# Attention softmax: each batch's division and probability copy moved ahead of the next batch's work, with fewer filler matmuls

## The chip, the cores and the metric

The kernel runs on one core of a Trainium2 chip. The metric is the device time of one execution in microseconds (us): the median over several runs. A profiled execution gives the trace; its time and its span (first to last instruction) are shown below.

## The reference

Two transformer blocks on 256 tokens of width 1024, all in float32. The parts that matter here are the two attentions:

```
# first block, MLA: 8 heads, queries in blocks of 128, chunk mask
s = (einsum(q_nope, k_nope) + einsum(q_rope, k_rope)) * ATTN_SCALE   # 128 queries x up to 256 keys
s = where(k_chunk <= q_chunk, s, -inf)
p = softmax(s)
o = einsum(p, v);  x = x + o @ wo
# second block, cross attention: 4 heads of 256, 256 memory tokens, no mask
s = einsum(q, k) * 256 ** -0.5;  p = softmax(s);  o = einsum(p, v);  x = x + o @ wo
```

Around them stand a pooling mixer, two mixtures of 32 experts (w_gate, w_up, w_down of every expert are read), a state-space and mLSTM mixer, and a convolutional feed-forward network.

## The kernel before

Each engine has its own instruction stream, written out by hand; they meet only at semaphores, and each engine runs its stream strictly in the written order. Weights come through a ring of six slots of 2 MB ("slabs") in one order: 96 slabs of the first expert layer, 7 of MLA, 96 of the second expert layer, then mixer, cross attention and feed-forward. The DMA of a slab waits until TensorE has finished the slab six before it (`slabs_done`, waited for at L546 and L528).

An attention is worked through in batches of one block of 128 queries and four heads. MLA has four batches (b = 0 to 3); batches 0 and 2 see 128 keys, 1 and 3 see 256. Cross attention has two, of 256 keys. For a batch b:

- TensorE (PE) computes the scores (L958 and L959 in MLA, L1197 in cross) into PSUM banks 2, 3 or 4, 5 and signals `att_sc`.
- VectorE (DVE) in `less_max` scales and masks them into `score` (L1813, or L1810 without a mask), takes the row maximum (L1814) and negates it (L1815, signals `att_sub`).
- ScalarE (ACT) in `exps` does the exponentials with their sums (L1396, one per head, signals `att_exp`).
- DVE in `divide` takes the reciprocal of the sums (L1821) and multiplies (L1822, signals `att_p`).
- PE transposes the probabilities into PSUM banks 6 and 7 (L867, `att_pt`); ACT copies them to `pT` in SBUF (L1408, `att_ptc`); PE multiplies by the values (L969 or L1209, `att_o`); ACT copies the result out (L1437 or L1554, `att_oc`).
- After the last batch PE runs the output projection (L982 in MLA, L1008 in cross), which waits for the last `att_oc`.

PE's stream is: scores(0), then for each b: scores(b+1), filler, transposes(b), values(b). Filler is `keep_busy` (L649): matmuls of constants into a bank that nobody reads. Each written fp32 matmul is two instructions in the profile, so 12 fillers show as x24; a transpose is one.

`score` and the small softmax tensors have two buffers. `less_max(b+1)` and `exps(b+1)` stand ahead of `divide(b)` and of the copy of batch b in the DVE and ACT streams of before.

Of the kernel before, what the change touches and what calls it, by code (L numbers as in the profile page):

```python
# [27 lines left out]
TT = T // P  # L28
# [222 lines left out]
MLA_BATCHES = HEADS // HB * TT  # L251


def key_tiles(batch):

    return batch % TT + 1 if batch < MLA_BATCHES else TT
# [46 lines left out]
def program(nc, a, out):  # L303
    with ExitStack() as ctx:
# [50 lines left out]
        def slab(n):  # L355
            return ring[:, n % RING, :]
# [266 lines left out]
        def _(pe):  # L623
            def slab_wait(n):
                pe.wait_ge(slab_loaded[n % RING], slab_bytes_due(n))

            def turn_norm(name):
                pe.wait_ge(s["norm_xn"], TT * (SCALED.index(name) + 1))
                turn(XN)
# [16 lines left out]
            def keep_busy(bank, n):  # L646

                for _ in range(n):
                    pe.matmul(PS[:, bank, 0:P], ones, ident, start=True, stop=True)  # L649
# [197 lines left out]
            def attend(first, batches, scores, values, busy):  # L847


                def score_mm(b):  # L850
                    if b >= 2:
                        pe.wait_ge(s["att_sub"], first + b - 1)
                    scores(b, 2 + 2 * (b % 2)).then_inc(s["att_sc"], 1)

                score_mm(0)
                for b in range(batches):
                    if b + 1 < batches:
                        score_mm(b + 1)
                    if first + b >= 1:
                        pe.wait_ge(s["att_ptc"], first + b)  # L860
                    keep_busy(6, busy)
                    pe.wait_ge(s["att_p"], first + b + 1)
                    kts = key_tiles(first + b)
                    for h in range(HB):
                        for kt in range(kts):
                            at = (h % 2 * TT + kt) * P
                            mm = pe.transpose(PS[:, 6 + h // 2, at:at + P], score[b % 2][:, h, kt * P:(kt + 1) * P], ident)  # L867
                    mm.then_inc(s["att_pt"], 1)
                    pe.wait_ge(s["att_ptc"], first + b + 1)
                    values(b).then_inc(s["att_o"], 1)  # L870

            def mla():
# [97 lines left out]
                                           start=(kt == 0), stop=(kt == qt))  # L970
                    return mm

                attend(0, MLA_BATCHES, scores, values, 12)
                keep_busy(6, 4)
                pe.wait_ge(s["att_oc"], MLA_BATCHES)
                for half in range(2):
# [190 lines left out]
            def cross():  # L1167
                def feature_half(n, x, half):

                    slab_wait(n)  # L1170
                    w = slab(n).rearrange("p (k n) -> p k n", k=KD)
                    for f in range(4):
                        for k in range(KD):
                            mm = pe.matmul(PS[:, 2 * half + f // 2, f % 2 * T:(f % 2 + 1) * T], w[:, k, f * P:(f + 1) * P], x[:, k, :], start=(k == 0), stop=(k == KD - 1))  # L1174
                    mm.then_inc(s["slabs_done"], 1)

                keep_busy(7, 16)
                turn_norm("cross")
                keep_busy(3, 3)
                hT_wait("cross")  # L1180
                feature_half(CROSS0, hT, 0)
                turn_norm("mem")
                feature_half(CROSS0 + 1, hT, 1)
                hT_wait("mem")
                for half in range(2):
                    pe.wait_ge(s["xq_act"], 2 * half + 2)
                    feature_half(CROSS0 + 2 + half, hmT, half)
                for half in range(2):
                    token_slab(CROSS0 + 4 + half, hmT, 4 + 2 * half)
                pe.wait_ge(s["xk_act"], 4)  # L1190

                def scores(b, bank):
                    if b == 1:
                        pe.wait_ge(s["v_dve"], 2 * TT + 1)
                    for h in range(XH):
                        for c in range(2):
                            mm = pe.matmul(PS[:, bank + h // 2, h % 2 * T:(h % 2 + 1) * T], qxT[:, 2 * h + c, b * P:(b + 1) * P], kxT[:, 2 * h + c, :],  # L1197
                                           start=(c == 0), stop=(c == 1))
                    return mm

                def values(b):
                    if b:
                        pe.wait_ge(s["att_oc"], MLA_BATCHES + b)
                    for h in range(XH):
                        for c in range(2):
                            at = (h % 2 * 2 + c) * P
                            d = (2 * h + c) * P
                            for kt in range(TT):
                                mm = pe.matmul(PS[:, h // 2, at:at + P], vx[:, kt, d:d + P], pT[:, h, kt, :], start=(kt == 0), stop=(kt == TT - 1))  # L1209
                    return mm  # L1210

                attend(MLA_BATCHES, TT, scores, values, 14)
                keep_busy(6, 4)
                pe.wait_ge(s["att_oc"], MLA_BATCHES + TT)
                for half in range(2):
                    token_slab(CROSS0 + 6 + half, oxT, 2 + 2 * half)
# [49 lines left out]
        def _(act):  # L1266
# [122 lines left out]
            def attend(first, batches, out_copy):  # L1389

                def exps(b):
                    nk = P * key_tiles(first + b)
                    act.wait_ge(s["att_sub"], first + b + 1)
                    v = score[b % 2][:, :, 0:nk]
                    for h in range(HB):
                        last = act.activation(v[:, h, :], v[:, h, :], ACT.Exp, bias=sm_less[b % 2][:, h:h + 1],  # L1396
                                              accum_out=sm_sum[b % 2][:, h:h + 1])
                    last.then_inc(s["att_exp"], 1)

                exps(0)  # L1400
                for b in range(batches):
                    if b + 1 < batches:
                        exps(b + 1)
                    kts = key_tiles(first + b)
                    act.wait_ge(s["att_pt"], first + b + 1)
                    if first + b >= 1:
                        act.wait_ge(s["att_o"], first + b)
                    act.activation(pT[:, :, 0:kts, :], PS[:, 6:8, :].rearrange("p b (h k n) -> p (b h) k n", h=2, k=TT)[:, :, 0:kts, :], ACT.Copy)\  # L1408
                       .then_inc(s["att_ptc"], 1)
                    act.wait_ge(s["att_o"], first + b + 1)  # L1410
                    out_copy(b).then_inc(s["att_oc"], 1)

# [160 lines left out]
        def _(dve):  # L1573
            steps = [0]

            def step(ins):

                steps[0] += 1
                ins.then_inc(s["dve_step"], 1)
                dve.wait_ge(s["dve_step"], steps[0])  # L1580
# [218 lines left out]
            def attend(first, batches, scale, mask):  # L1799

                def less_max(b):
                    nk = P * key_tiles(first + b)
                    v = score[b % 2][:, :, 0:nk]
                    bank = 2 + 2 * (b % 2)
                    ps = PS[:, bank:bank + 2, :].rearrange("p b (h n) -> p (b h) n", h=2)[:, :, 0:nk]
                    dve.wait_ge(s["att_sc"], first + b + 1)
                    if b >= 2:
                        dve.wait_ge(s["att_pt"], first + b - 1)
                    if mask is None:
                        step(dve.tensor_scalar(v, ps, scale, None, ALU.mult))  # L1810
                    else:
                        m = mask[:, b % TT:b % TT + 1, 0:nk].to_broadcast([P, HB, nk])
                        step(dve.scalar_tensor_tensor(v, ps, scale, m, ALU.mult, ALU.add))  # L1813
                    step(dve.tensor_reduce(sm_max, v, AX.X, ALU.max))  # L1814
                    dve.tensor_scalar(sm_less[b % 2], sm_max, -1.0, None, ALU.mult).then_inc(s["att_sub"], 1)  # L1815

                def divide(b):
                    nk = P * key_tiles(first + b)
                    v = score[b % 2][:, :, 0:nk]
                    dve.wait_ge(s["att_exp"], first + b + 1)  # L1820
                    step(dve.reciprocal(sm_inv[b % 2], sm_sum[b % 2]))  # L1821
                    dve.tensor_tensor(v, v, sm_inv[b % 2][:, :, None].to_broadcast([P, HB, nk]), ALU.mult).then_inc(s["att_p"], 1)  # L1822

                less_max(0)
                for b in range(batches):
                    if b + 1 < batches:
                        less_max(b + 1)
                    divide(b)

            def rotate(o, x, c, sn):  # L1830

# [451 lines left out]
```

## Time and profile before

| | before |
|---|---|
| median of 3 runs | 1804.64 us (1804.29 to 1807.39) |
| profiled execution | 1804.14 us |
| its span | 1802.2 us |
| PE busy | 1676.7 us (93%) |
| DVE / ACT / POOL busy | 452.6 / 229.9 / 94.0 us |
| MLA attention in the profiled span | from about 595 to 636.7 us |
| cross attention | from about 1503.4 to 1530.7 us |

Busy shares say little here: PE's busy time includes filler. What counts is what each stage waits for last. A timeline row reads: start, duration, engine, line, operation, output<-inputs, shape and count, and in brackets the idle time of the engine before it and what ended that.

### The profile page before, as it was taken

What the parts mean: (1) busy time and instruction counts of PE and PEld (TensorE: products, weight loads), DVE (VectorE), ACT (ScalarE), POOL (GpSimd) and SP (SyncE); (2) the same over time, 40 slices, a digit from 0 to 9 for tenths busy, and PEclk for the clock granted to TensorE, in tenths of its full rate; (3) what the DMA queues carried; (4) which work ended last, traced back from release to release, by engine and by line L of the source; (5) the groups of instructions that cost most, each with busy time, mean ns of one, the idle gap of its engine ahead of it and who ended that gap; (6) DMA issues with size and microseconds to landing.
All of it is one profiled execution on the core that took longest, in us unless ns stands there. A gap on an engine that the chain in (4) does not pass through costs nothing.

```text
span 1802.2 us, 23159 instructions
## 1 busy us (share of the span) xinstructions
PE 1676.7 (93%) x9571; PEld 1062.6 (59%) x9571; DVE 452.6 (25%) x962; ACT 229.9 (13%) x500; POOL 94.0 (5%) x163
## 2 busy tenths in 40 slices
PE   8899998988899899999999988899999999999998
PEld 7655444444447767554444444485776776588853
DVE  4211111111122313221111111338762202134411
ACT  2110000000021311100000000211220212100000
POOL 2200000000000000940000000000000000000000
PEclk9999999999999999999999999999999999999999
DMA  9699999999995124999999999963223442344400
GB/s 333 235 406 427 427 426 427 424 427 425 427 406 181 73 94 163 406 426 427 427 425 426 426 426 425 380 233 113 98 106 129 163 140 94 105 141 157 170 24 23
DMA packets 104279, 504.09 MB, mean 280 GB/s; under 512 B 16698, under 2 KB 42651, under 8 KB 71451
## 3 DMA queue, kind: packets, MB, share of 16 engines
q1 hardware_dynamic: 102811, 498.90, 69.1%
q10 hardware_dynamic: 1408, 4.36, 0.6%
q8 instruction: 42, 0.69, 0.2%
q14 instruction: 18, 0.15, 0.0%
HBM read 502.19 MB, written 1.05 MB: 279 GB/s over the span
## 4 chain that ended last, share of the span: by engine, by line
PE 56%; DMA 32%; DVE 7%; issue 2%; ACT 2%; SPq 1%; POOL 0%; DVEq 0%; POOLq 0%
DMA ring<-in_w_up 31%; PE PS L763 12%; PE PS L1232 8%; PE PS L997 4%; PE PS L1242 4%; PE PS L1008 4%; PE PS L806 3%; PE PS L1174 3%; PE PS L714 2%; PE PS L1164 2%; PE PS L1155 2%; PE PS L982 2%; PE PS L792 1%; PE PS L649 1%; ACT XN L1289 1%
## 5 line engine op out<-in xcount | busy, mean ns | idle before, releaser
L763 PE MATMUL PS<-ring,arena 128*64 128x256 f32 x4096 | 465.1, 381 | 65.2 <-DMA ring<-in_w_up 52.7
L763 PEld LDWEIGHTS PS<-ring,arena 128*64 128x64 f32 x4096 | 295.3, 137 | 256.6 <-DMA ring<-in_w_up 72.7
L806 PE MATMUL PS<-ring,arena 128*64 128x512 f32 x1024 | 233.9, 598 | 1.1 <-ACT arena L1352 1.1
L1748 DVE TENSOR_TENSOR arena<-PS,arena 128x256 f32<-128x256 f32 x64 | 27.2, 424 | 735.6 <-ACT arena L1346 735.6
L806 PEld LDWEIGHTS PS<-ring,arena 128*64 128x64 f32 x1024 | 68.2, 136 | 157.7 <-issue 157.7
L1232 PE MATMUL PS<-hT,ring 128*128 128x256 f32 x704 | 152.2, 379 | 0.6 <-issue 0.6
L1232 PEld LDWEIGHTS PS<-hT,ring 128*128 128x128 f32 x704 | 133.7, 190 | 18.9 <-issue 0.8
L792 PE MATMUL PS<-arena,hT 64*128 64x512 f32 x512 | 127.2, 615 | 1.9 <-ACT arena L1361 1.9
L997 PE MATMUL PS<-hT,ring 128*128 128x256 f32 x448 | 99.7, 384 | 3.8 <-ACT arena L1490 2.5
L997 PEld LDWEIGHTS PS<-hT,ring 128*128 128x128 f32 x448 | 85.7, 192 | 16.6 <-issue 3.5
L1352 ACT ACTIVATE arena<-PS 128x256 f32<-128x256 f32 x64 | 24.6, 384 | 521.1 <-PE PS L779 521.1
L649 PE MATMUL PS<-const 128*128 128x128 f32 x636 | 82.8, 289 | 6.9 <-DMA const<-in_const 6.9
L649 PEld LDWEIGHTS PS<-const 128*128 128x128 f32 x636 | 80.2, 204 | 10.6 <-DMA const<-in_const 6.9
L1361 ACT ACTIVATE arena<-PS 128x512 f32<-128x512 f32 x64 | 38.2, 597 | 306.2 <-PE PS L806 306.2
L1242 PE MATMUL PS<-ring,arena 128*128 128x512 f32 x176 | 75.7, 592 | 0.0
L792 PEld LDWEIGHTS PS<-arena,hT 64*128 64x128 f32 x512 | 44.1, 186 | 41.5 <-issue 30.2
L1242 PEld LDWEIGHTS PS<-ring,arena 128*128 128x128 f32 x176 | 33.4, 190 | 41.7 <-issue 41.4
L1008 PE MATMUL PS<-ring,arena 128*128 128x512 f32 x128 | 55.4, 593 | 0.2 <-ACT arena L1554 0.2
L1760 DVE SCALAR_TENSOR_TENSOR hT<-hT,arena 128x512 f32<-128x512 f32 x64 | 51.8, 810 | 0.4 <-PE PS L792 0.2
L1905 DVE TENSOR_SCALAR arena<-PS,VT 128x256 f32<-128x256 f32 x52 | 24.9, 537 | 100.9 <-PE PS L1232 93.2
L1910 DVE SCALAR_TENSOR_TENSOR arena<-PS,VT,arena 128x255 f32<-128x255 f32 (+2 forms) x112 | 46.8, 475 | 1.2
L1289 ACT ACTIVATE XN<-X 128x1024 f32<-128x1024 f32 x18 | 18.9, 1050 | 189.6 <-DVE X L2084 83.4
(375 smaller groups left out, 1329.5 us busy)
## 6 DMA issues: line engine op xcount, KB each, us to landing
ring<-in_w_gate SPq DMA_DIRECT2D x64, 2048.0 KB, 25.5
ring<-in_w_up SPq DMA_DIRECT2D x64, 2048.0 KB, 25.6
ring<-in_w_down SPq DMA_DIRECT2D x64, 2048.0 KB, 24.6
ring<-in_f_w_up SPq DMA_DIRECT2D x22, 1024.0 KB, 6.5
ring<-in_w_in SPq DMA_DIRECT2D x9, 2048.0 KB, 14.5
ring<-in_f_w_down SPq DMA_DIRECT2D x5, 2048.0 KB, 7.8
ring<-in_x_wkv SPq DMA_DIRECT2D x4, 2048.0 KB, 8.5
ring<-in_wo SPq DMA_DIRECT2D x2, 2048.0 KB, 13.4
```

Of the source, the lines that this page charges most:

```text
L649: pe.matmul(PS[:, bank, 0:P], ones, ident, start=True, stop=True)
L763: mm = pe.matmul(PS[half * WINDOW:(half + 1) * WINDOW, bank, m * half_f:(m + 1) * half_f], xw[bank][:, k, :], mat[:, k, half * half_f:(hal ...
L792: mm = pe.matmul(PS[:, 4 + 2 * t + half, :], buf[rows, t * P:(t + 1) * P], y2[rows, :], start=first, stop=last, skip_group_check=True)
L806: mm = pe.matmul(PS[half * WINDOW:(half + 1) * WINDOW, 3, :], hidT[:, w, k * WINDOW:(k + 1) * WINDOW], mat[:, k, half * 512:(half + 1) * 5 ...
L997: mm = pe.matmul(PS[:, b, f % 2 * T:(f % 2 + 1) * T], w[:, k, f * P:(f + 1) * P], x[:, k, :], start=(k == 0), stop=(k == kx - 1))
L1008: mm = pe.matmul(PS[:, bank + t, :], x[:, k, t * P:(t + 1) * P], w[:, k, :], start=(k == 0), stop=(k == kx - 1))
L1174: mm = pe.matmul(PS[:, 2 * half + f // 2, f % 2 * T:(f % 2 + 1) * T], w[:, k, f * P:(f + 1) * P], x[:, k, :], start=(k == 0), stop=(k == K ...
L1232: mm = pe.matmul(PS[:, 2 * (j % 2) + h, f * T:(f + 1) * T], w[:, k, h, f * P:(f + 1) * P], hT[:, k, :], start=(k == 0), stop=(k == KD - 1))
L1242: mm = pe.matmul(PS[:, 4 + 2 * t + half, :], gF[:, c, t * P:(t + 1) * P], w[:, c - 4 * j, half * 512:(half + 1) * 512], start=(c == 0), st ...
L1361: act.activation(y2, PS[:, 3, :], ACT.Copy).then_inc(g["y_sbuf"], 1)
L1760: dve.scalar_tensor_tensor(gates2, slots[:, 0, :], slot_of[:, w, bass.ds(linear(e, 1, 0), 1)], slots[:, 1, :], ALU.is_equal, ALU.mult).the ...
L1910: ins = dve.scalar_tensor_tensor(v, ps(f)[:, 0:T - back], taps[f][back], v, ALU.mult, ALU.add)
```

## The change

Three edits. On DVE, `divide(b)` stands ahead of `less_max(b+1)`. On ACT, the copy of batch b's probabilities stands ahead of `exps(b+1)`; the output copy stays behind `exps(b+1)`. On PE, the filler per batch goes from 12 to 3 in MLA and from 14 to 4 in cross attention; the four fillers behind the last batch stay. No instruction other than filler is added or removed, no transfer is changed, and no buffer.

```diff
-                attend(0, MLA_BATCHES, scores, values, 12)
+                attend(0, MLA_BATCHES, scores, values, 3)
...
-                attend(MLA_BATCHES, TT, scores, values, 14)
+                attend(MLA_BATCHES, TT, scores, values, 4)
...
                 exps(0)
                 for b in range(batches):
-                    if b + 1 < batches:
-                        exps(b + 1)
                     kts = key_tiles(first + b)
                     act.wait_ge(s["att_pt"], first + b + 1)
                     if first + b >= 1:
                         act.wait_ge(s["att_o"], first + b)
                     act.activation(pT[:, :, 0:kts, :], PS[:, 6:8, :].rearrange("p b (h k n) -> p (b h) k n", h=2, k=TT)[:, :, 0:kts, :], ACT.Copy)\
                        .then_inc(s["att_ptc"], 1)
+                    if b + 1 < batches:
+                        exps(b + 1)
                     act.wait_ge(s["att_o"], first + b + 1)
                     out_copy(b).then_inc(s["att_oc"], 1)
...
                 less_max(0)
                 for b in range(batches):
+                    divide(b)
                     if b + 1 < batches:
                         less_max(b + 1)
-                    divide(b)
```

DVE in MLA, from the end of `less_max(0)` to `less_max(3)`: 128x512 or 4x128 rows belong to batches 0 and 2, 128x1024 rows to batches 1 and 3; `XN` holds the scores, `soft` and `stat` the row maxima and sums.

```order
 L1815 TENSOR_SCALAR soft<-stat 128x4
+L1821 RECIPROCAL soft<-soft 128x4
+L1822 TENSOR_TENSOR XN<-XN,soft 128x4x128
 L1813 SCALAR_TENSOR_TENSOR XN<-PS,arena 128x1024
 L1814 TENSOR_REDUCE stat<-XN 128x4
 L1815 TENSOR_SCALAR soft<-stat 128x4
 L1821 RECIPROCAL soft<-soft 128x4
-L1822 TENSOR_TENSOR XN<-XN,soft 128x4x128
+L1822 TENSOR_TENSOR XN<-XN,soft 128x1024
 L1813 SCALAR_TENSOR_TENSOR XN<-PS,arena 128x4x128
```

The division of batch 0 now comes before the 1024-wide maximum of batch 1, and that of batch 1 before the maximum of batch 2.

ACT in MLA, at the same place: `arena<-PS` from L1408 (L1406 in the changed kernel) is the copy of the transposed probabilities, L1437 the output copy.

```order
 L1396 ACTIVATE XN,soft<-XN,soft 128x128 x4
+L1406 ACTIVATE arena<-PS 128x4x128
 L1396 ACTIVATE XN,soft<-XN,soft 128x256 x4
-L1408 ACTIVATE arena<-PS 128x4x128
 L1437 ACTIVATE arena<-PS 128x4x128
+L1406 ACTIVATE arena<-PS 128x1024
 L1396 ACTIVATE XN,soft<-XN,soft 128x128 x4
-L1408 ACTIVATE arena<-PS 128x1024
 L1437 ACTIVATE arena<-PS 128x4x128
```

Each copy has moved ahead of the next batch's four exponentials; the output copy has not.

PE in cross attention: scores of batch 1, filler, transposes (L867) and values (L1209) of both batches.

```order
 L1197 MATMUL PS<-arena 128x256 x16
-L649 MATMUL PS<-const 128x128 x14
+L649 MATMUL PS<-const 128x128 x4
 L867 MATMUL PS<-const,XN 128x128 x8
 L1209 MATMUL PS<-arena 128x128 x16
-L649 MATMUL PS<-const 128x128 x14
+L649 MATMUL PS<-const 128x128 x4
 L867 MATMUL PS<-const,XN 128x128 x8
```

Only the filler counts differ; PE's order is as before.

## Rows read from the trace of the kernel before

**Rows 1.** The page: span and chain by line

```profile
span 1802.2 us, 23159 instructions
...
DMA ring<-in_w_up 31%; PE PS L763 12%; PE PS L1232 8%; PE PS L997 4%; PE PS L1242 4%; PE PS L1008 4%; PE PS L806 3%; PE PS L1174 3%; PE PS L714 2%; PE PS L1164 2%; PE PS L1155 2%; PE PS L982 2%; PE PS L792 1%; PE PS L649 1%; ACT XN L1289 1%
```

**Rows 2.** Timeline of the weight queue, SP, around MLA attention

```profile
589.64 0.33 SPq L546 DMA_DIRECT2D ring<-in_w_up  x1
650.67 0.38 SPq L546 DMA_DIRECT2D ring<-in_w_down  x1
...
699.41 0.34 SPq L546 DMA_DIRECT2D ring<-in_w_up  x1
```

**Rows 3.** Timeline of MLA attention, batches 0 to 2

```profile
596.98 0.69 DVE L1813 SCALAR_TENSOR_TENSOR XN<-PS,arena 128x512 f32<-128x512 f32 x1 [2.14 <-PE PS L959]
...
600.09 0.19 ACT L1396 ACTIVATION_READ_ACCUMULATOR XN<-XN,soft 128x1 f32 x1
...
600.43 1.23 DVE L1813 SCALAR_TENSOR_TENSOR XN<-PS,arena 128x1024 f32<-128x1024 f32 x1 [1.84 <-PE PS L959]
...
603.15 0.51 ACT L1396 ACTIVATE XN<-XN,soft 128x256 f32<-128x256 f32 x1 [2.87 <-DVE soft L1815]
603.23 0.69 DVE L1822 TENSOR_TENSOR XN<-XN,soft 128x512 f32<-128x512 f32 x1
...
603.98 0.66 PE L867 MATMUL PS<-const,XN 128*128 128x128 f32 x4 [0.90 <-DVE XN L1822]
...
605.13 0.57 ACT L1408 ACTIVATE arena<-PS 128x512 f32<-128x512 f32 x1
...
605.76 1.33 PE L969 MATMUL PS<-arena 128*128 128x128 f32 x8 [1.13 <-ACT arena L1408]
...
610.37 0.69 DVE L1813 SCALAR_TENSOR_TENSOR XN<-PS,arena 128x512 f32<-128x512 f32 x1 [6.45 <-PE PS L959]
...
612.10 1.22 DVE L1822 TENSOR_TENSOR XN<-XN,soft 128x1024 f32<-128x1024 f32 x1
...
613.38 1.09 PE L867 MATMUL PS<-const,XN 128*128 128x128 f32 x8 [0.36 <-DVE XN L1822]
...
615.58 2.05 PE L969 MATMUL PS<-arena 128*128 128x128 f32 x16 [1.11 <-ACT arena L1408]
...
621.13 1.22 DVE L1813 SCALAR_TENSOR_TENSOR XN<-PS,arena 128x1024 f32<-128x1024 f32 x1 [7.81 <-PE PS L959]
```

**Rows 4.** Timeline of MLA attention, last batch and output projection

```profile
626.16 1.22 DVE L1822 TENSOR_TENSOR XN<-XN,soft 128x1024 f32<-128x1024 f32 x1
...
627.77 4.15 PE L649 MATMUL PS<-const 128*128 128x128 f32 x24
...
631.75 1.04 PE L867 MATMUL PS<-const,XN 128*128 128x128 f32 x8
...
636.68 27.69 PE L982 MATMUL PS<-ring,arena 128*128 128x512 f32 x64
```

**Rows 5.** Timeline of cross attention

```profile
1511.67 0.19 ACT L1396 ACTIVATION_READ_ACCUMULATOR XN<-XN,soft 128x1 f32 x1
...
1516.81 3.84 PE L1209 MATMUL PS<-arena 128*128 128x128 f32 x32 [1.11 <-ACT arena L1408]
...
1520.48 3.29 PE L649 MATMUL PS<-const 128*128 128x128 f32 x28
...
1523.61 1.04 PE L867 MATMUL PS<-const,XN 128*128 128x128 f32 x8
...
1530.71 27.73 PE L1008 MATMUL PS<-ring,arena 128*128 128x512 f32 x64 [0.22 <-ACT arena L1554]
```

**Rows 6.** Windows: PE, PEld, DVE, ACT, POOL busy, granted clock, DMA share, GB/s

```profile
594.90:636.70 41.80, 35.15 (x241) 32.81 (x241) 12.57 (x20) 12.94 (x41) 0.00 (x0) 0.92 0.03 13
1503.40:1530.70 27.30, 23.87 (x177) 22.17 (x175) 9.22 (x12) 8.27 (x21) 0.00 (x0) 1.00 0.24 77
...
607.00:610.00 3.00, 3.00 (x16) 3.00 (x16) 0.00 (x0) 0.60 (x1) 0.00 (x0) 0.50 0.00 0
```

## The prediction

> **What bounds the kernel now.** The chain that ended last [rows 1] is PE nearly everywhere, except inside the expert layers, where it is the DMA of the weights. So I first asked whether time saved in the attentions reaches the end. SP issues a slab at 589.64 and its next only at 650.67, when the first half of the output projection has freed a ring slot; the one after the next pause (699.41) again follows PE [rows 2]. During MLA attention hardly a byte moves: 13 GB/s [rows 6]. The weight stream of the second expert layer is therefore hung on PE's progress and starts earlier by whatever attention saves. Cross attention is followed by PE work only: the rows of the chain behind it are PE lines (L1232, L1242) [rows 1]. I carry both savings to the end in full.
>
> Next, which wait ends last inside an attention. The timeline [rows 3] shows the old order at work. The exponentials of batch 0 are done at 600.28 (600.09 + 0.19), but DVE is free only behind the maximum of batch 1, and its multiply (L1822) starts at 603.23; the transposes begin at 603.98. They are four instructions, done before 604.7, and then the copy L1408 starts at 605.13 only, because the exponentials of batch 1 (begun 603.15) are ahead of it. At the end [rows 4] the division of batch 3 is done at 627.38 (626.16 + 1.22), but 24 filler instructions take PE from 627.77 to 631.92, and the transposes start at 631.75. In cross attention [rows 5] 28 filler instructions run from 1520.48, and the transposes behind them start at 1523.61.
>
> Third, the clock. Over MLA attention the granted clock is 0.92 of full, over cross attention 1.00 [rows 6]. In 607 to 610 it is 0.50, that is 1.2 GHz instead of 2.4. PE had just waited 0.90 us before the transposes and 1.13 us before the values [rows 3]. A second such piece lies on the last filler: 24 instructions take 4.15 us, where 28 take 3.29 in cross attention [rows 4, 5].
>
> **Prices, from the rows.** One 128-column instruction at full clock: (3.29 - 0.20)/28 = 0.11 us, with some 0.2 us from its last start to a result. Row maximum of 256 keys until the exponentials start: 603.15 - 600.43 = 2.72. Four exponentials of 256 keys: 605.13 - 603.15 = 1.98. Division from the end of the exponentials to the first transpose: 0.24 (reciprocal and step) + 1.22 + 0.06 = 1.52 for 256 keys, 0.99 for 128 (L1822 takes 0.69). Transposes to values of 256 keys: 615.58 - 613.38 = 2.20. For 128 keys: 0.66 + 0.04 + 0.57 + 0.06 = 1.33. Values(1) to scores(3) readable: 621.13 - 615.58 = 5.55. Last transposes to output projection: 636.68 - 631.75 = 4.93 in MLA, 1530.71 - 1523.61 = 7.10 in cross [rows 3 to 5].
>
> **MLA in the new order, at full clock.** The start is unchanged: maximum(0) begins at 596.98, exponentials(0) end at 600.28. Transposes(0) then start at 601.27 (+0.99; three fillers, 6 x 0.11 behind scores(1), end before that), values(0) at 602.60 instead of 605.76. Values(0) and scores(2) are 24 instructions, 2.6 us, so scores(2) is readable at about 605.4. DVE takes maximum(1) behind division(0): 601.24 + 2.72 = 603.96, which is 0.8 later than before; this is what the reorder costs, and it is on the new chain. Exponentials(1) end at 605.94, transposes(1) at 607.46, values(1) at 609.66 instead of 615.58, scores(3) readable at 609.66 + 5.55 = 615.21. Batch 2 hides here: DVE does its maximum behind division(1), by about 609.1, ACT its exponentials behind copy(1), and PE its transposes behind scores(3) and three fillers, its copy being done near 617.0. Maximum(3): 615.21 + 2.72 = 617.93. Exponentials to 619.91, transposes(3) at 621.43, and 4.93 later, at 626.36, the output projection. Before: 636.68. Gain 10.3.
>
> **Cross at full clock.** Exponentials(0) end at 1511.86 [rows 5]; transposes(0) 1513.38, values(0) 1515.58. Its 32 instructions take 1520.48 - 1516.81 = 3.67, then four fillers 0.88: transposes(1) at 1520.13. Division(1) doesn't hold them: maximum(1) from 1513.3 gives exponentials at 1516.0, probabilities by 1519.5. Plus 7.10: 1527.23, before 1530.71. Gain 3.5, of which ten fillers make 2.2 and the reorder 1.3. Together 13.8 at full clock.
>
> **What less filler takes back.** PE now pauses longer: from about 606.1 to 607.5 and, after the transposes, 1.3; before the last transposes some 2.9, after them 1.3; in cross 2.2 and 1.2 (from 1511.2). The pauses that preceded a fall in the trace were shorter, 0.90 and 1.13, while 0.36 and 1.11 around batch 1 brought none [rows 3]. So I count three falls, one at each pair. What one costs: the clock of 0.92 over 41.8 us makes 8% of 41.8 = 3.3 us for two, 1.7 each. A check: values(0) at 605.76 and 24 instructions would have made scores(2) readable near 608.6 at full clock, and DVE got them at 610.37. Part of a fall lies in PE's own pauses, where it costs nothing, so I take 1.0 each, between 0 and 1.7: 3 us. Zero is one end for this term; the other is a fall in four of the six batches at full price, 6.8.
>
> The Trainium skill ("TensorE: Matmul & The Clock Gate", in "Part 1: The HAM clock gate") says that a kernel alternating short matmul bursts with waits oscillates: it is throttled again in each wait and starts each burst at the lower clock. The page speaks against cutting filler. The trace agrees in kind (two falls in four MLA batches), but cross attention with pauses of its own kept 1.00. By the page the sum would have a fall in every batch; from rows that is the rival below.
>
> Sum: 13.8 - 3.0 = 10.8. Against the profiled execution's 1804.14 this is 1793.3. The median stands 0.5 above that execution, so the forecast is **1793.8**.
>
> **Rivals.**
> A fall in every batch: six at 1.7 are 10.2, leaving 3.6: 1801.0. For it the longer pauses; against it that batch 1 of MLA, batch 2, and values(1) of cross run behind long unbroken work.
> The reorder does nothing (the copy or the division still ends up behind something): only the filler goes, 4.3 at MLA's end and 2.2 in cross, less one fall: about 1799. Against it, the division at 603.23 and the copy at 605.13 were visibly held by what stood ahead of them.
> The clock falls and stays at half through both attentions: PE on the new chain is scores(0) 1.9, transposes(1) 0.9, values(1) 1.8, scores(3) 3.5, transposes(3) 0.9, values(3) and filler 2.7 in MLA, and 3.5 + 0.9 + 3.6 + 0.9 + 0.9 + 3.6 in cross, 25 together; it doubles, and more comes onto the chain. 13.8 - 25 = -11: **slower, 1815 or more**. It decides from some 14 us of extra PE time. Against it: in the rows the clock was back at full soon after steady work.
> MLA's saving is absorbed in the weight stream: only cross is left, 3.5 less one fall: 1802. Against it stand [rows 2].
> No fall costs anything: 1790.8.
>
> **Numbers.** Chances: forecast with one to four paid falls (1791.5 to 1796.5) 0.72; no paid fall 0.08; fall in every batch 0.07; reorder idle 0.06; absorbed 0.03; half clock throughout 0.02; something unseen, of either sign, 0.02. The range takes 13.8 with no loss, and 13.8 - 6.8 = 7.0: 1790.5 to 1797.6. The measurement can tell about 0.2%, 3.6 us: faster needs 1801.0 or less. Faster 0.93 (half of the every-batch case lies at the edge), same 0.04, slower 0.03.
>
> **What the changed profile would show.** First copy of probabilities near 602 instead of 605.13, and ahead of the 256-wide exponentials, which start near 604.0. Output projection of MLA at 626 to 629 instead of 636.68, of cross 2 to 3.5 us sooner relative to its scores. Pieces of 0.5 clock near the last transposes of MLA and the first values of cross. The gap from the output projection's start to the end of the span unchanged at 1802.2 - 636.68 less cross's gain. I am wrong if that gap grows, if DVE reaches the maxima so late that PE waits for scores' consumers more than the pauses above, or if the clock row shows much more than 10 us at half.

## The result

| | before | changed |
|---|---|---|
| executions | 11 | 11 |
| median | 1805.6 us (1803.78 to 1813.89) | 1799.39 us (1794.75 to 1803.40) |
| ratio | | 0.9959, 95% interval 0.9947 to 0.9972 |
| profiled execution, its span | 1804.14, 1802.2 us | 1794.75, 1792.8 us |
| MLA attention, first scores to output projection | 41.79 us | 34.09 us |
| cross attention, the same | 27.3 us | 26.6 us |

The change is faster, by 0.41%, some 6 to 7 us. I had forecast 1793.8 with a range of 1790.5 to 1797.6. The direction was right, and the measured median lies 1.8 us above the range. The profiled execution of the changed kernel came out at 1794.75, inside it, but it is the fastest of the eleven. A single profile is one draw from a spread.

The measured 1799.39 is also what the prediction gives for its rival "the reorder does nothing" (about 1799). That the numbers meet is chance: the traces below show both reorders at work, and order_only and fill_only exclude that rival.

### The profile after

MLA attention of the changed kernel, timeline. L1406 is the copy that was L1408.

```profile
599.68 0.69 DVE L1822 TENSOR_TENSOR XN<-XN,soft 128x512 f32<-128x512 f32 x1
600.28 1.22 DVE L1813 SCALAR_TENSOR_TENSOR XN<-PS,arena 128x1024 f32<-128x1024 f32 x1
600.42 0.66 PE L867 MATMUL PS<-const,XN 128*128 128x128 f32 x4 [0.20 <-DVE XN L1822]
601.11 0.60 ACT L1406 ACTIVATE arena<-PS 128x512 f32<-128x512 f32 x1 [1.68 <-PE PS L867]
...
602.99 0.51 ACT L1396 ACTIVATE XN<-XN,soft 128x256 f32<-128x256 f32 x1 [1.28 <-DVE soft L1815]
...
606.59 1.09 PE L867 MATMUL PS<-const,XN 128*128 128x128 f32 x8 [1.21 <-DVE XN L1822]
...
608.80 2.05 PE L969 MATMUL PS<-arena 128*128 128x128 f32 x16 [1.11 <-ACT arena L1406]
...
614.34 1.23 DVE L1813 SCALAR_TENSOR_TENSOR XN<-PS,arena 128x1024 f32<-128x1024 f32 x1 [3.13 <-PE PS L959]
...
620.65 1.09 PE L867 MATMUL PS<-const,XN 128*128 128x128 f32 x8 [2.73 <-DVE XN L1822]
621.78 1.02 ACT L1406 ACTIVATE arena<-PS 128x1024 f32<-128x1024 f32 x1 [2.17 <-PE PS L867]
622.86 3.78 PE L969 MATMUL PS<-arena 128*128 128x128 f32 x16 [1.11 <-ACT arena L1406]
626.44 1.92 PE L649 MATMUL PS<-const 128*128 128x128 f32 x8
```

This execution reaches the attention 0.84 us earlier (scores at 594.05 instead of 594.89). With that taken off, the walk holds step by step: transposes(0) at 601.26 against 601.27, transposes(1) at 607.43 against 607.46, maximum(3) at 615.18 against 615.21, transposes(3) at 621.49 against 621.43. Compare [rows 3]: the copy no longer stands behind exponentials, and the division no longer behind the maximum. Then the last step misses. The 16 value instructions take 3.78 us; in [rows 3] the same 16 take 2.05. They run at half clock, and so does the filler behind them (8 instructions in 1.92 us).

Windows of the same kernel, columns as in [rows 6]: both attentions whole, and behind each the piece at half clock.

```profile
594.00:628.10 34.10, 26.31 (x168) 23.96 (x169) 12.68 (x20) 13.53 (x41) 0.00 (x0) 0.91 0.04 17
621.90:628.60 6.70, 5.74 (x25) 5.62 (x26) 0.00 (x0) 2.80 (x4) 0.00 (x0) 0.50 0.00 0
1494.70:1521.30 26.60, 22.15 (x137) 20.47 (x135) 9.23 (x12) 8.27 (x21) 0.00 (x0) 0.87 0.25 79
1506.00:1512.60 6.60, 5.73 (x27) 5.74 (x28) 2.57 (x4) 2.89 (x9) 0.00 (x0) 0.50 0.00 0
```

The same for the two pieces at half clock in MLA attention of the kernel before:

```profile
606.70:609.90 3.20, 3.20 (x17) 3.20 (x17) 0.00 (x0) 0.60 (x1) 0.00 (x0) 0.50 0.00 0
627.20:630.40 3.20, 3.20 (x17) 3.20 (x17) 0.19 (x1) 0.60 (x1) 0.00 (x0) 0.50 0.03 5
```

In the changed kernel PE's clock fell to 1.2 GHz once in each attention and stayed there for some 6.8 us. Before, there were these two pieces of some 3.4 us in MLA and none in cross, where the clock is 1.00 [rows 6]. In cross attention of the changed kernel the piece covers nearly all of values(0):

```profile
1504.66 1.09 PE L867 MATMUL PS<-const,XN 128*128 128x128 f32 x8 [2.01 <-DVE XN L1822]
...
1506.87 6.61 PE L1209 MATMUL PS<-arena 128*128 128x128 f32 x32 [1.11 <-ACT arena L1406]
```

6.61 us here, 3.84 in [rows 5]. That is why cross gained 0.7 us and not the 3.5 of the full-clock walk.

The rest of the program shifted as forecast. The weight queue followed PE (answering to [rows 2]):

```profile
642.33 0.38 SPq L546 DMA_DIRECT2D ring<-in_w_down  x1
```

From MLA's output projection to the first cross scores it is 866.6 us in this trace and 866.7 in that of before, and from cross attention's output projection to the end 271.5 in both. Nothing was absorbed or given back there. Of the 9.4 us between the two spans, 7.7 lie in MLA, 0.7 in cross and 0.8 ahead of MLA, in code that is the same.

### The profile page after: what moved, and what is told of

Same layout as the page of the kernel before. It is cut to its first block, busy times and chain, and to the rows that moved or that the text cites. A ratio compares the mean times of both kernels' runs of the same rounds, so it can differ in the third digit from the quotient of the medians.

```text
span 1792.8 us, 22935 instructions
## 1 busy us (share of the span) xinstructions
PE 1662.4 (93%) x9459; PEld 1048.6 (58%) x9459; DVE 452.7 (25%) x962; ACT 229.8 (13%) x500; POOL 94.2 (5%) x163
## 4 chain that ended last, share of the span: by engine, by line
PE 55%; DMA 32%; DVE 7%; issue 2%; ACT 2%; SPq 1%; POOL 0%; DVEq 0%; POOLq 0%
DMA ring<-in_w_up 32%; PE PS L763 12%; PE PS L1232 8%; PE PS L997 4%; PE PS L1242 4%; PE PS L1008 4%; PE PS L806 3%; PE PS L1174 3%; PE PS L714 2%; PE PS L1164 2%; PE PS L1155 2%; PE PS L982 2%; PE PS L792 1%; ACT XN L1289 1%; PE PS L637 1%
## 5 line engine op out<-in xcount | busy, mean ns | idle before, releaser
L649 PE MATMUL PS<-const 128*128 128x128 f32 x524 | 67.1, 283 | 6.5 <-DMA const<-in_const 6.5
L649 PEld LDWEIGHTS PS<-const 128*128 128x128 f32 x524 | 64.5, 198 | 10.1 <-DMA const<-in_const 6.5
L1008 PE MATMUL PS<-ring,arena 128*128 128x512 f32 x128 | 55.4, 593 | 0.2 <-ACT arena L1554 0.2
```

The costliest lines, as they stand in the source:

```text
L1008: mm = pe.matmul(PS[:, bank + t, :], x[:, k, t * P:(t + 1) * P], w[:, k, :], start=(k == 0), stop=(k == kx - 1))
```

## The experiments

Theory A says that the missing microseconds are half clock which the cut filler brings. Theory B says that the reorder costs them, or that filler is merely time in PE's way. Medians of before beside the experiments were 1806.88 (34 executions), 1806.21 (23) and 1806.78 (27). The last columns are the two attentions in each profiled execution, first scores to output projection, and the granted clock over them. pause_fill and best have six executions each, best_again ten, the others eleven or twelve.

| kernel | filler MLA, cross | median | ratio to before (95%) | MLA us, clock | cross us, clock |
|---|---|---|---|---|---|
| before | 12, 14 | see above | | 41.8, 0.92 | 27.3, 1.00 |
| change | 3, 4 | 1799.39 | 0.9959 (0.9947 to 0.9972) | 34.1, 0.91 | 26.6, 0.87 |
| after_again | 3, 4 | 1799.91 | 0.9960 (0.9942 to 0.9977) | 35.9, 0.86 | 26.6, 0.87 |
| order_only | 12, 14 | 1797.85 | 0.9952 (0.9932 to 0.9972) | 34.8, 1.00 | 26.1, 1.00 |
| fill_only | 3, 4 | 1808.49 | 1.0015 (0.9997 to 1.0033) | 43.7, 0.77 | 27.7, 0.88 |
| fill_8_8 | 8, 8 | 1794.75 | 0.9941 (0.9921 to 0.9960) | 32.0, 1.00 | 24.8, 1.00 |
| pause_fill | 3, 4 + pauses | 1794.84 | 0.9941 (0.9919 to 0.9963) | 31.6, 1.00 | 25.2, 0.93 |
| pause_again | 3, 4 + pauses | 1798.89 | 0.9953 (0.9936 to 0.9969) | 31.6 | 25.2 |
| dve_only | 12, 14 | 1811.92 | 1.0026 (1.0010 to 1.0043) | 40.3, 0.96 | 32.3, 0.89 |
| act_only | 12, 14 | 1805.82 | 0.9994 (0.9977 to 1.0011) | 37.7 | 27.3 |
| best | 8; 12 and 0; + pauses | 1793.91 | 0.9938 (0.9914 to 0.9961) | 32.0, 1.00 | 23.4, 1.00 |
| best_again | the same | 1794.57 | 0.9934 (0.9913 to 0.9955) | 32.0 | 23.4 |
| before_pause | 12, 14 + pauses | 1805.65 | 0.9986 (0.9968 to 1.0004) | 38.6, 1.00 | 27.3, 1.00 |

### The reorders without the filler cut

```diff
-                attend(0, MLA_BATCHES, scores, values, 3)
+                attend(0, MLA_BATCHES, scores, values, 12)
...
-                attend(MLA_BATCHES, TT, scores, values, 4)
+                attend(MLA_BATCHES, TT, scores, values, 14)
```

> The two reorders with the old filler of 12 and 14. Theory A (the clock): the missing microseconds of the change were lost to half clock, because the cut filler lets the clock fall and keeps it down for longer pieces. With full filler PE has no long pause left, so no fall inside either attention: the attentions take about 34.2 and 25.8 us, 8 to 9 us below before, and the executions lie close together, near 1797. Theory B (the order itself costs the missing time, the later row maximum on DVE): then the filler adds its own time to that, and this kernel gains less than the change, 3 to 5 us, 1801 to 1802.

Windows over both attentions:

```profile
596.00:630.80 34.80, 31.20 (x240) 29.42 (x241) 12.70 (x20) 12.54 (x41) 0.00 (x0) 1.00 0.04 16
1497.60:1523.70 26.10, 23.65 (x178) 22.16 (x176) 9.23 (x12) 8.32 (x21) 0.00 (x0) 1.00 0.25 81
```

Full clock throughout, and 60.9 us for both attentions against 60.7 in the change's fastest execution and 62.5 in its other trace. The cut of 9 and 10 filler per batch was therefore worth nothing in sum. Of the 8.2 us against before, 3.2 are the two falls of before that are gone (MLA attention in the old order takes 38.6 us at full clock, see before_pause below), and some 5 the new order. B had this kernel behind the change by a clear margin, and it isn't; its median is even 1.5 to 2 us lower, which the intervals don't separate. The expected close spread did not come: 1794.77 to 1804.56.

### The filler cut without the reorders

```diff
-                attend(0, MLA_BATCHES, scores, values, 12)
+                attend(0, MLA_BATCHES, scores, values, 3)
...
-                attend(MLA_BATCHES, TT, scores, values, 14)
+                attend(MLA_BATCHES, TT, scores, values, 4)
```

> The cut filler (3 and 4) with the old order. Theory A: the pauses grow in the old order too, the clock falls once or twice more and stays down longer in MLA, so it is slower than before by 2 to 5 us, 1807 to 1811. Theory B: filler is only time in PE's way; 4.3 us less at the end of MLA and 2.2 us less in cross, so 6 us faster, near 1799.

Windows over MLA attention and its three pieces at half clock:

```profile
596.00:639.70 43.70, 31.86 (x168) 28.97 (x169) 12.57 (x20) 12.91 (x41) 0.00 (x0) 0.77 0.03 14
604.90:611.70 6.80, 5.89 (x26) 5.49 (x27) 0.17 (x1) 2.57 (x8) 0.00 (x0) 0.50 0.01 2
615.20:621.90 6.70, 5.59 (x25) 5.19 (x26) 0.00 (x0) 1.29 (x3) 0.00 (x0) 0.50 0.00 0
628.90:635.60 6.70, 5.82 (x26) 5.37 (x26) 1.54 (x3) 2.54 (x8) 0.00 (x0) 0.50 0.00 0
```

MLA attention holds 36 filler matmuls fewer and takes 1.9 us longer, at a mean clock of 0.77. B's 6 us gain is excluded (the interval ends at 0.9997). A's slowdown of 2 to 5 us shows in the trace; in the times it is 1.6 us by medians, with an interval that still touches no change.

### Filler in between: 8 and 8

```diff
-                attend(0, MLA_BATCHES, scores, values, 3)
+                attend(0, MLA_BATCHES, scores, values, 8)
...
-                attend(MLA_BATCHES, TT, scores, values, 4)
+                attend(MLA_BATCHES, TT, scores, values, 8)
```

> The reorders with filler 8 in both attentions. Theory A: filler that ends just before PE would have to wait anyway costs next to nothing at full clock and keeps the clock up; attentions about 32 and 25 us, 3 to 4 us below the change in the median, 1794 to 1796, and less spread. Theory B: between the change and the reorders with full filler, at best equal to the change.

```profile
597.30:629.30 32.00, 27.89 (x209) 25.93 (x209) 12.69 (x20) 12.74 (x41) 0.00 (x0) 1.00 0.05 19
1496.10:1520.90 24.80, 21.23 (x154) 19.55 (x152) 9.23 (x12) 8.33 (x21) 0.00 (x0) 1.00 0.27 85
```

Both stages keep the full clock, and both are shorter than with less filler and with more. The walk had put MLA at full clock at 626.36 - 594.89 = 31.5 us; this is 32.0. The smaller spread that Theory A expected did not come: 1792.19 to 1802.23. The median is 4.6 to 5.2 us under the change's; the intervals overlap.

### The change again

> The changed kernel once more, for a second trace and for times on the same chip as the others. Theory A: the time falls with the granted clock of the execution (0.992 gave 1794.8, 0.986 gave 1803.4), and a slower execution shows its extra half-clock pieces in the two attentions or next to them. Theory B: a slower execution shows longer waits at full clock.

```profile
597.30:633.20 35.90, 28.14 (x169) 25.50 (x170) 12.69 (x20) 13.55 (x41) 0.00 (x0) 0.86 0.04 16
612.70:616.00 3.30, 3.30 (x16) 3.12 (x15) 0.87 (x2) 1.39 (x6) 0.00 (x0) 0.50 0.00 0
626.40:633.00 6.60, 5.49 (x26) 5.09 (x25) 0.00 (x0) 2.25 (x3) 0.00 (x0) 0.50 0.00 0
1510.40:1517.00 6.60, 5.67 (x26) 5.67 (x27) 2.63 (x4) 2.95 (x9) 0.00 (x0) 0.50 0.00 0
```

This execution has a span of 1797.3, close to that of the median execution, so it is the better one to explain the median with. Against the first trace of the change it is 4.5 us longer: 1.8 in MLA attention, where the clock fell a second time, and 3.2 before it (scores at 597.26 instead of 594.05), less 0.5 between the attentions. The 3.2 lie in code that the change does not touch, and not in or next to the attentions, where the expectation had put them. From 30 to 62 us, in the first router, the clock of the first trace of the change is 0.95, of before 0.84, of this one 0.79:

```profile
30.00:62.00 32.00, 26.21 (x156) 24.57 (x157) 17.57 (x78) 6.72 (x18) 15.45 (x63) 0.79 0.81 297
```

Across the eleven executions of the change, span follows clock: 1792.8 and 1792.9 us at 0.992, 1796.5 to 1797.5 at 0.989 to 0.990, 1801.5 at 0.986. B had expected longer waits at full clock. Ahead of MLA attention, where most of the difference lies, PE was idle for 54.3 us in the first trace and for 52.3 in the second, so there are none.

### Filler where PE waits

The waits for `att_oc` are those that the values of the batch have in any case; they now also stand ahead of the filler, as it writes into the bank that the values overwrite.

```diff
                     mm.then_inc(s["att_pt"], 1)
+                    if first == 0 and b >= 2:
+                        pe.wait_ge(s["att_oc"], b - 1)
+                    if first and b:
+                        pe.wait_ge(s["att_oc"], first + b)
+                    keep_busy(b % 2 if first == 0 else 0, (3, 5)[kts - 1])
                     pe.wait_ge(s["att_ptc"], first + b + 1)
```

> The changed kernel (filler 3 and 4) with filler added where PE waits for the copy of the probabilities: 3 for a batch of 128 keys, 5 for 256, between transposes and values, into a bank that the values overwrite. Theory A (clock): the work added fits the wait (some 0.9 and 1.3 us), so it costs nothing at full clock and makes falls rarer and shorter; attentions about 33 and 24.2 us instead of 35 and 26.6, some 3 to 4 us faster than the change, 1795 to 1797. Theory B (clock not the cause, PE's queue is): the added matmuls only delay the values, up to 0.3 us per batch, 0 to 2 us slower than the change.

```profile
596.80:628.40 31.60, 27.42 (x201) 25.28 (x201) 12.69 (x20) 12.82 (x41) 0.00 (x0) 1.00 0.04 18
1495.00:1520.20 25.20, 22.97 (x157) 21.58 (x155) 9.23 (x12) 8.28 (x21) 0.00 (x0) 0.93 0.26 84
1506.20:1509.50 3.30, 3.30 (x18) 3.30 (x17) 1.26 (x2) 2.89 (x9) 0.00 (x0) 0.50 0.00 0
```

Filler added, stage shorter: MLA 31.6 us instead of 34.1 and 35.9, cross 25.2 instead of 26.6, where one piece of 3.4 us at half clock is left. That piece begins at the same place as in the change, 11.2 us behind the first scores; there PE had a pause of 1.11 us at its start and the clock stayed down for 6.8 us, here filler stands in that pause and it lasts half as long. Repeated:

> The same kernel as pause_fill, a second time. Theory A: between 1794 and 1797, below the change's 1799.4 to 1799.9 again. Otherwise its first lead of 5 us over the change was chance, and it comes out near 1799.

The profiled execution repeats 31.6 and 25.2, but the median is 1798.89, above the 1794 to 1797 that I expected and near the 1799 that I had named as the sign that the first lead was chance. The twelve times fall in two groups, 1792.3 to 1793.8 and 1797.8 to 1802.9. The attentions are shorter in both traces; the lead in the median of whole executions, 5 us the first time and 1 the second, is not settled by these runs.

### One reorder at a time

dve_only is the kernel before with this alone:

```diff
                 for b in range(batches):
+                    divide(b)
                     if b + 1 < batches:
                         less_max(b + 1)
-                    divide(b)
```

> Only DVE's reorder, with the old filler 12 and 14 and the old order on ACT. If the two reorders pay only together: the division is early, but the copy of batch b still stands behind the exponentials of b+1, which now start later because the maximum of b+1 is later. MLA about 41 us as before, cross about 30 to 31 us instead of 27.3: slower by 2 to 4 us. If each reorder pays by itself: about half of the gain of both, 3 to 5 us faster.

Timeline of its cross attention:

```profile
1515.23 1.23 DVE L1822 TENSOR_TENSOR XN<-XN,soft 128x1024 f32<-128x1024 f32 x1
...
1516.58 1.04 PE L867 MATMUL PS<-const,XN 128*128 128x128 f32 x8
...
1519.09 0.51 ACT L1396 ACTIVATE XN<-XN,soft 128x256 f32<-128x256 f32 x1 [4.10 <-DVE soft L1815]
...
1521.07 1.00 ACT L1408 ACTIVATE arena<-PS 128x1024 f32<-128x1024 f32 x1
...
1522.12 6.66 PE L1209 MATMUL PS<-arena 128*128 128x128 f32 x32 [4.51 <-ACT arena L1408]
```

The transposes are done by 1517.6, but the copy waits until 1521.07 behind exponentials which now start only at 1519.09, after the delayed maximum. PE pauses 4.51 us, the clock falls, and the values take 6.66 us. This half of the change costs 4.7 us by its ratio (0.26%) and 5.7 by medians, more than the 2 to 4 expected; in cross it takes 32.3 us, where 30 to 31 were expected.

act_only has the other half:

```diff
-                    if b + 1 < batches:
-                        exps(b + 1)
                     kts = key_tiles(first + b)
...
                        .then_inc(s["att_ptc"], 1)
+                    if b + 1 < batches:
+                        exps(b + 1)
```

> Only ACT's reorder, old filler, old order on DVE. If they pay only together: the copy has nothing to overtake as long as the transposes come late, since division(b) is behind maximum(b+1); MLA 37.4 to 40 us, cross 27.3 as before: 1 to 4 us faster, most of it from batches whose copy waited for exponentials. If each pays by itself: 3 to 5 us faster.

MLA takes 37.7 us and cross 27.3, as expected for the halves paying only together. Over whole executions the ratio is 0.9994, no difference that these runs can tell, where 1 to 4 us were expected. In the trace the 4.1 us that MLA gained on before were lost again in the router of the second expert layer, where the clock fell and in before did not: from MLA's output projection to the cross scores it is 870.5 us instead of 866.7. The same 30 us, counted from the output projection, in act_only and in before:

```profile
664.00:694.00 30.00, 27.22 (x163) 26.19 (x162) 16.35 (x76) 4.93 (x12) 0.63 (x1) 0.83 0.14 57
667.00:697.00 30.00, 25.87 (x189) 24.91 (x189) 17.11 (x78) 7.06 (x15) 0.62 (x1) 1.00 0.14 58
```

dve_only has these falls too, and fill_only some; whether the kernels bring them or they fell there by chance is not shown, with one trace each. At full clock and with filler 12, MLA takes 38.6 us in the old order (before_pause), 37.7 with ACT's half and 34.8 with both, and cross 27.3, 27.3 and 26.1: ACT's half alone is worth 0.9 us, both are worth some 5. The two halves are one change: -0.1% and +0.3% alone, -0.5% together.

### The best of these, and a cross-check

best adds to pause_fill a filler of 8 in MLA, and 12 before the first and none before the second transposes of cross:

```diff
-                    keep_busy(6, busy)
+                    keep_busy(6, busy[b] if isinstance(busy, tuple) else busy)
...
-                attend(0, MLA_BATCHES, scores, values, 3)
+                attend(0, MLA_BATCHES, scores, values, 8)
...
-                attend(MLA_BATCHES, TT, scores, values, 4)
+                attend(MLA_BATCHES, TT, scores, values, (12, 0))
```

> Both reorders, filler 8 per batch in MLA, 12 before the first transposes of cross and none before the second (PE is itself late there), and the filler of 3 or 5 in the pause before the values. Theory A: no fall inside either attention, about 31.5 and 23.2 us, that is some 2 us below the kernel with filler 8 and 8: 1792 to 1793.5. Theory B: more filler than the change, so no better than it, 1799.

> The same kernel as best, for more executions beside before_pause and pause_again. Theory A: attentions 31.5 to 32 and 23.2 to 23.4 us again, median 1792 to 1794. Otherwise: 1795 or more.

```profile
595.70:627.70 32.00, 31.46 (x241) 29.69 (x241) 12.70 (x20) 12.74 (x41) 0.00 (x0) 1.00 0.04 18
1493.40:1516.80 23.40, 22.74 (x165) 20.98 (x163) 9.23 (x12) 8.28 (x21) 0.00 (x0) 1.00 0.28 90
```

55.4 us for both attentions, in both traces (before 69.1): 13.7 us less, as the full-clock walk had promised (13.8). MLA is 0.5 us above the walk and cross 0.4 below it, with other filler than the walk's, so that the sums agree so closely is partly luck. Medians 1793.91 and 1794.57 both lie above what was expected (1792 to 1793.5, and 1792 to 1794); their ratios are 0.9938 and 0.9934: faster than before, and by medians some 5 us faster than the change, with intervals that overlap its own. Against fill_8_8 (1794.75) there is no difference that these runs show, though its attentions are 1.4 us shorter.

before_pause is the kernel before with the same pause filler and nothing else changed:

> The kernel before, with nothing but filler added: 3 or 5 matmuls between transposes and values, in a pause in which PE waits for the copy. Theory A (clock): adding work makes it faster, since the falls inside MLA go away; MLA 38.2 to 39 us instead of 41.8 (40.6 as a mean over executions), cross 27.1 to 27.3; 2 to 3.5 us faster, 1803.5 to 1805 where before has 1806.5. Theory B (queue): no change or slower by up to 1 us.

```profile
597.60:636.20 38.60, 35.47 (x273) 33.32 (x273) 12.58 (x20) 12.93 (x41) 0.00 (x0) 1.00 0.04 17
```

MLA goes from 41.8 us at 0.92 to 38.6 at 1.00, by adding matmuls (the 40.6 of the expectation was not measured in any trace). The median is 1.1 us lower, less than the 2 to 3.5 expected, and the ratio 0.9986 (0.9968 to 1.0004) doesn't exclude no change; in the trace of the stage it is plain.

## Why the prediction missed

**That attention time reaches the end.** Right: 866.6 against 866.7 us between the attentions, and the slab issue moved with PE.

**The new order at full clock.** Right, within some 0.15 us at every step of MLA up to transposes(3), and in cross up to transposes(0) (1504.66 less the 1494.69 of its scores, 9.97 us, against 1513.38 - 1503.42 = 9.96).

**What the reorder costs.** Right: with maximum(1), exponentials(1) come 0.7 us later (602.99 + 0.84 = 603.83 against 603.15), where I had 0.8. I had not priced either half alone; dve_only shows that the division moved forward by itself is a loss.

**"What less filler takes back": wrong in size, and this put the time outside the range.** I counted three falls at 1.0 us each, after pieces of 3.4 us. The traces show two (change) and three (after_again), so the count held. The price, the term "1.0 each", did not. In the first trace MLA took 34.1 us where the walk says 31.5, cross 26.6 where it says 23.8: 2.6 and 2.8 us for one fall each. What differs is the length. In before PE worked without a pause through both pieces at half clock, and they ended after 3.4 us; in the change PE pauses inside those two pieces (busy 5.7 of 6.7 and of 6.6 us), and they last 6.8. All the pieces in the attentions of these traces divide in this way, and pause_fill halves one by filling its pause. Elsewhere it does not hold: in the first router of after_again the clock stays at half for as long with PE busy throughout (last section). Together 13.8 - 8.4 = 5.4 us were lost in the first trace and 13.8 - 6.6 = 7.2 in the second, against my 3.0. The forecast is off by 5.6 us. In the second trace, which lies at the median, this term makes 4.2 of them, in the first 2.4. One more is the kernel before, whose median over eleven executions is 1805.6 and not the 1804.64 of three: of the gain I forecast 10.8 us, and 6.2 were measured. A sign of being wrong that I had named came true as well, much more than 10 us at half clock: 13.7 us in the attentions of the first trace and 17.1 in the second, where before has 6.8.

**The step from profile to median.** Also wrong. I added 0.5 us, the difference for before. The profiled execution of before (1804.14) lay 1.5 us under the median of its eleven executions and 2.1 to 2.7 under the medians beside the experiments, that of the change 4.6 us under its own. What parts the change's two traces is falls of the clock in the first router and in MLA. I had no term for how far one profile can lie from the median.

The Trainium skill ("TensorE: Matmul & The Clock Gate", in "Terms") prices a fall as the time at the lower clock times one half. By that, 6.8 us cost an estimated 3.4, and two of them 6.8; the traces show 2.6 and 2.8, less because part of each piece lies in PE's waits. With pieces of 6.8 us that rule would have come nearer than my 1.0. In "HAM oscillation — how this bites in real kernels" the same page describes a kernel whose wait is longer than the burst of work before it, and which is throttled again in every one. The prediction took from it a fall in every batch. The traces do not agree in that: the clock fell in two of the six batches in the first trace of the change, three in the second, and four in fill_only. In kind they agree, since with the old order the cut of the filler took MLA from 41.8 to 43.7 us.

## What to carry to other kernels

Put filler where the engine waits, and measure by the stage and its granted clock, not by how little filler is left: here 3 was worse than 8 and no better than 12, and filler in a wait cost nothing. Reorders of a software pipeline come in sets: moving one engine's step alone can lengthen the wait that the other engine's step was to end. When a change moves clock behaviour, forecast a distribution; one profile can lie 5 us beside the median.

## What the runs showed of the hardware

The executions of the changed kernel differ by 9 us (1794.75 to 1803.40) with the same instructions in each, and the longer ones have the lower mean granted clock. 0.992 on 1792.8 us and 0.986 on 1801.5 us are 29 and 50 us at half clock, so some 22 us more at half clock go with 8.7 us more, 0.4 us for each.

In the attentions the clock fell after short pauses of PE: 0.90 and 1.13 us in the kernel before, 2.73 and 1.11 in MLA and 2.01 and 1.11 in cross of the changed kernel. In act_only pauses of 0.90 and 0.69 us around the short batches brought none. Every piece at half clock inside the attentions in which PE had no pause was over after some 3.4 us, and every one in which it paused lasted some 6.8.

Neither is a rule for the whole program. The clock of before also falls behind matmuls of 8 columns that follow each other without a pause (L1032), and that of after_again stays at half in the first router though PE never pauses. The first two rows are from before, the third is from after_again:

```profile
1187.00:1190.20 3.20, 3.20 (x29) 3.16 (x28) 0.00 (x0) 0.08 (x1) 0.00 (x0) 1.00 0.97 316
1190.30:1193.60 3.30, 3.30 (x10) 2.74 (x10) 0.17 (x1) 2.46 (x4) 0.00 (x0) 0.50 1.01 387
35.80:42.50 6.70, 6.70 (x33) 6.38 (x33) 4.20 (x29) 0.63 (x5) 0.66 (x3) 0.50 0.98 418
```

Where the falls land differs between executions of the same kernel: MLA attention of the change has one in the first trace and two in the second. The amount of filler moves them: the traces with 8 or with 12 and both reorders have none in the attentions. What else sets them was not tested.
